# Another order for the state steps and the elementwise work in a chunked recurrence

## The diff under test

The text that sets the order of the steps in an iteration is replaced. The four S now stand among the P steps and the first four I steps, and the E steps stand one before each pair of the last eight I steps. The number of steps of each kind and what each step does stay as they are.

```diff
         for m in range(NCH):
-            text = ("P L IP L IP L IP L I E I S E I I E S I E I S I I S I" if m % 2 == 0 else
-                    "P IP IP IP E I I E I S E I S I E I S I I S I")
-            text = "S S S S" if m == NCH - 1 else "P IP IP IP I S I I S I I S I I S I" if m == NCH - 2 else text
+            text = ("P L S IP L IP S L IP S L I S E I I E I I E I I E I I" if m % 2 == 0 else
+                    "P S IP IP S IP S I S E I I E I I E I I E I I")
+            text = "S S S S" if m == NCH - 1 else "P S IP IP S IP S I S I I I I I I I I" if m == NCH - 2 else text
             chunk = {"P": m + 1, "I": m + 1, "S": m, "E": m + 2, "L": m + 2}
```

## The program it belongs to

```python
def step(state, inp):
    r_t, w_t, k_t, v_t, kk_t, a_t = inp
    sa = jnp.einsum('bhvk,bhk->bhv', state, -kk_t)
    state = (state * w_t[:, :, None, :]
             + sa[..., None] * (kk_t * a_t)[:, :, None, :]
             + v_t[..., None] * k_t[:, :, None, :])
    y_t = jnp.einsum('bhvk,bhk->bhv', state, r_t)
    return state, y_t
...
_, y = lax.scan(step, state0, (tm(r), tm(decay), tm(k), tm(v), tm(kk), tm(a)))
```

## Where the time went without the edit

| | |
|---|---|
| median of 3 executions | 3857.95 us (3854.82 to 3860.0) |
| profiled execution, its own time | 3858.69 us |
| its span in the profile | 3857.5 us |
| TensorE busy | 3038.1 us, 79% |
| VectorE busy | 1734.1 us, 45% |
| granted TensorE clock, mean | 0.873 of full |
| 64x64 products of the recurrence (L1738) | first at 1995.6, last at 2471.0 us |
| of these, TensorE busy | 304.8 us, idle just before them 120.6 us |

### Profiler output for the unedited kernel

The page is one execution under the profiler, slowest core; times in us unless marked ns, Lnnn a source line. Parts: engine busy times, 40 slices in busy tenths (PEclk is TensorE's granted clock), DMA queues, the critical chain, the costliest instruction groups (busy, mean ns, idle before and its releaser), DMA issues. The chain is left out here.

```text
span 3857.5 us, 49949 instructions
## 1 busy us (share of the span) xinstructions
PE 3038.1 (79%) x21040; PEld 2423.4 (63%) x21040; DVE 1734.1 (45%) x2873; ACT 1016.7 (26%) x1724; POOL 380.5 (10%) x322
## 2 busy tenths in 40 slices
PE   5968869499999995839967777777757788877776
PEld 4865637388888873628836666556645585545665
DVE  5125551633333335544446776543443326644343
ACT  3113443311111113331121211322322214452232
POOL 2001210300000001110012222110111100001011
PEclk7987979699999997869968898978878888988888
DMA  2100001111111110111100000111002110001101
GB/s 67 44 26 23 23 12 33 33 44 55 44 55 44 54 34 22 44 75 50 44 1 3 3 3 3 45 44 39 27 18 83 49 67 1 1 1 44 39 28 60
DMA packets 170000, 133.12 MB, mean 35 GB/s; under 512 B 5504, under 2 KB 162858, under 8 KB 168754
## 3 DMA queue, kind: packets, MB, share of 16 engines
q1 hardware_dynamic: 169778, 129.93, 10.8%
HBM read 116.25 MB, written 13.66 MB: 34 GB/s over the span
## 5 line engine op out<-in xcount | busy, mean ns | idle before, releaser
L658 PE MATMUL ps<-r,r 128*128 128x512 f32 (+1 forms) x2304 | 929.5, 403 | 257.5 <-DVE r L479 135.5
L659 PE MATMUL ps<-r,r 128*128 128x512 f32 (+1 forms) x2304 | 917.6, 398 | 0.0
L660 PE MATMUL ps<-r,r 128*128 128x512 f32 (+1 forms) x2304 | 916.6, 398 | 0.0
L658 PEld LDWEIGHTS ps<-r,r 128*128 128x128 f32 x2304 | 446.0, 194 | 402.3 <-issue 273.0
L660 PEld LDWEIGHTS ps<-r,r 128*128 128x128 f32 x2304 | 447.9, 194 | 94.2
L659 PEld LDWEIGHTS ps<-r,r 128*128 128x128 f32 x2304 | 449.0, 195 | 87.3
L640 DVE TENSOR_TENSOR r<-sb,r 128x1024 fp32r<-128x1024 f32 (+1 forms) x152 | 193.7, 1275 | 531.4 <-ACT r L632 522.0
L1738 PE MATMUL ps<-sb 64*64 64x64 f32 (+2 forms) x8832 | 304.8, 228 | 120.6 <-DVE sb L1988 29.9
L1738 PEld LDWEIGHTS ps<-sb 64*64 64x64 f32 (+1 forms) x8832 | 283.8, 138 | 149.8 <-issue 98.0
L632 ACT CAST r<-sb 128x1024 fp32r<-128x1024 f32 (+1 forms) x152 | 154.3, 1015 | 637.2 <-DMA sb<-in_a_w_in 216.8
L486 POOL TENSOR_TENSOR r<-sb,r 128x1024 fp32r<-128x1024 f32 (+1 forms) x53 | 147.2, 2789 | 1252.5 <-ACT r L466 1252.5
(11 more groups left out here) (247 smaller groups left out, 3713.2 us busy)
## 6 DMA issues: line engine op xcount, KB each, us to landing
sb<-in_a_w_in SPq DMA_DIRECT2D x29, 512.0 KB, 4.0
sb<-in_w_out SPq DMA_DIRECT2D x24, 512.0 KB, 4.0
sb<-in_w_ffn_gate SPq DMA_DIRECT2D x22, 512.0 KB, 4.1
sb<-in_w_ffn_up SPq DMA_DIRECT2D x22, 512.0 KB, 3.8
sb<-in_w_ffn_down SPq DMA_DIRECT2D x11, 1024.0 KB, 5.0
xs<-sb SPq DMA_DIRECT2D x2, 4096.0 KB, 14.5
sb<-xs SPq DMA_DIRECT2D x2, 4096.0 KB, 12.3
sb<-in_b_w_in SPq DMA_DIRECT2D x16, 512.0 KB, 3.9
```

The costliest lines, as they stand in the source:

```text
L658: pe.matmul(bank, self.hi[:, q, :], hi, start=(q == 0), stop=False)
L659: pe.matmul(bank, self.hi[:, q, :], lo, start=False, stop=False)
L660: ins = pe.matmul(bank, self.lo[:, q, :], hi, start=False, stop=(q == self.nk - 1))
```

## Timing with the edit

The kernel now needs 1.3% more time.

The changed kernel takes 3908.34 us, median of 4 executions (3904.49 to 3910.49), against 3856.39 us before on the same chip; the ratio is 1.0129, with a 95% interval of 1.0109 to 1.0149. That is 50 us by the ratio (the medians lie 52 us apart), above the forecast range.

What follows compares the result with a forecast made beforehand. The prediction took a per-chunk chain of inverse steps between TensorE and VectorE as the limit, neither engine full; odd +1.0 and even -0.4 us gave +0.6 per pair, seven pairs, +4 us: 3861 us, range 3842 to 3880.

Steps and rivals of the forecast that it cites:

- The end of the iteration: End of each iteration: without the output step, 2.3 us, the last inverse step leaves 0.75 us idle; gain 1.55 us per iteration.
- 0.6 us longer forecast: Whole pair of iterations: odd +1.0 us and even -0.4 us, summed to +0.6 us per pair.
- The first levels of odd iterations: Inverse steps one to five, odd iterations: three state steps, 4.6 us, join 3.9 us of matrix work; plus 3.1 us.
- the 8.5 us that the forecast has for a stretch bound by TensorE: Inverse steps one to five, odd iterations: the length once three state steps fall in, 8.5 us instead of 5.4.
- The head and first levels of even iterations: Early part of even iterations, 11.9 us: low-rank work leaves gaps for part of the state steps' 6.1 us; plus 1.6 us.
- the estimate of 4.5 us of idle time: Early part of even iterations: an estimated 4.5 us of idle time to take all 6.1 us of state steps.
- the collision for banks: Even iterations: state steps collide over banks 0, 1, 7, filling half the idle time; 2.3 us more per pair, 3878 us.
- The late levels: Late inverse levels, with one elementwise step per level and no state steps: should give back an estimated 0.5 us per iteration.

## Looking back

### Why the prediction was wrong

The forecast was 3861 us, 3842 to 3880; the kernel took 3908.34 us, 1.0129 times the time before. The main cause is that the change takes the four state steps of a chunk out of the late levels of the inverse and the end of the iteration and puts them into the head and the first levels. With these steps alone moved the kernel took 1.0147 times the time before, with the elementwise steps moved instead 1.0005 times. In what follows an iteration has four stretches: the head (masks of the chunk products), the first levels of the inverse (one and two), the late levels (three to five), and the end (rest step, fix step, start of the next products). The first levels grew by 5.9 us per pair of an even and an odd iteration, and the gain at the ends that was to pay for most of this did not come: in the late levels the state steps had been about half of TensorE's instructions (120 of 218 in an odd iteration); without them the clock falls to 1.2 GHz, and the end of each iteration, which is a chain through TensorE, runs at half speed in odd iterations and in part of the even ones. A second cause is that the output product of the state steps, now ahead of the decay scan in VectorE's order, holds up the scan and the mask that level 3 waits for. Keeping the clock up with unread products took the ratio from 1.0129 to 1.0086, doing the scan ahead of the output product took it to 1.0112, which by its interval cannot be told from the change, and both together to 1.0035. So 36 of the 50 us are these two costs together; the products, which did not hold the clock in every iteration, are worth 17 us alone, and 30 us once the scan is early.

- **The end of the iteration, forecast 1.55 us shorter: this step failed.** The sum had 0.75 us of new idle time in place of 2.3 us of output product. It priced the end by the matrix rate of the trace before, 0.032 us per instruction, read where the granted clock was 1.00, and had no term for what moving the state steps away does to that clock. Averaged over the iterations, the end went from 5.47 to 5.51 us (even) and from 5.39 to 6.27 us (odd), at mean clocks of 0.63 and 0.50 instead of 1.00. The shortening that was forecast is there once the clock is held: with the added unread products and the clock at 1.00, the end took 4.20 us, 1.2 us less than before. Measured against the forecast, the end costs 4.0 us more per pair of iterations, of the 5.8 us by which the whole pair missed (0.6 us longer forecast, 6.4 measured). The Trainium skill, in TensorE: Matmul & The Clock Gate, Part 1: The HAM clock gate, states that a gate sets the array's clock by how busy TensorE has recently been, at either 1.2 or 2.4 GHz. The trace agrees: TensorE's busy time in the late levels fell from 7.91 of 12.01 us to 3.90 of 9.86 us from an odd iteration of the kernel before to one of the kernel after, and the clock in the end behind them from 1.00 to 0.50.
- **The first levels of odd iterations, forecast 3.1 us longer: too low, 4.4 us.** That they would fill with matrix work was right: the records show 132 matrix instructions there in one odd iteration before and 276 in one after, 144 more, as forecast. The forecast read an iteration that ran at the upper clock. Against such a one (5.05 us, of them 3.49 busy) that of the kernel after is 5.4 us longer (10.41, of them 7.54 busy): 4.1 us of work and 1.3 us of idle time. The idle time is the hold-up on VectorE, which was overlooked: VectorE waits 1.49 us for the output product and then does four more instructions before the mask, while TensorE idles for 3.03 us. With the scan ahead of that wait the stretch was 1.3 us shorter on average, and 8.8 us in four of seven iterations, near the 8.5 us that the forecast has for a stretch bound by TensorE. The average grew by only 4.4 us because four of the seven stretches before ran at about 0.54 and took 6.6 us.
- **The head and first levels of even iterations, forecast 1.6 us longer: the number came out, partly by luck.** They went from 17.0 to 18.6 us on average. But five of the seven first levels before ran below the upper clock, and all seven after at 1.00, which the forecast did not consider. Against the two that ran at 1.00 before (15.7 us with the head, 4.4 of them idle), the growth is 2.9 us, and 2.9 us of idle time are left after. So the estimate of 4.5 us of idle time was good, but only a third of it was filled. Doing the scan early took 0.5 us off the first levels; whether the collision for banks that was named as the strongest way to a slower kernel accounts for any of the rest, no run shows.
- **The late levels, forecast 0.5 us shorter: about right on average, 0.3 us.** Odd ones lost 1.2 us, even ones gained 0.6 us. TensorE's clock does not set their length: holding it up left them at 9.8 us.

With the unread products and the early scan the kernel is still 0.35% slower than before, some 13 us. What is left is mostly the state steps in the first levels (per pair 4.1 us more there than before, against 1.4 us less at the ends and 0.9 less in the late levels), and a clock that still falls behind four of seven even iterations. No run isolates this remainder.

### What to carry to other kernels

Work that fills the waits of a chain can also keep TensorE's clock up for the links behind it: before it is moved away, ask how busy that leaves TensorE, and price what follows at both clock levels. Look at the clock of each stretch and not only at the mean, also in the kernel before: a stretch that is read in one iteration can be at the other level in the next. Work moved to a place where TensorE is already busy makes that place longer by about its own length (here 4.1 us of work, with 1.3 us of waiting on top). In an in-order queue, put what depends on nothing recent ahead of the wait for a long product.

### What the runs showed of the hardware

Adding matrix work made the kernel faster: 270 unread products (six in each of three gaps of fifteen chunks) took 17 us off, with intervals that just touch, and 30 us off with the scan early, with intervals far apart. One product of the summing step (L1860), 384 columns wide, took 0.91 us at the upper clock (with the unread products added) and 1.65 us at the lower (without them).

VectorE's two multiplications of an elementwise step (L1842, L1843) became much shorter in the change, though nothing in them was altered. First the kernel before (2010 to 2469 us), then the kernel after (2010 to 2510 us), by line; the columns are count, busy us, mean ns, idle before.

```profile
L1843 DVE TENSOR_TENSOR sb<-sb 128x384 f32<-128x384 f32 x15 | 18.2, 1215 | 0.0
L1799 POOL TENSOR_TENSOR sb<-sb 128x384 f32<-128x384 f32 x15 | 17.8, 1186 | 0.0
...
L1842 DVE TENSOR_TENSOR sb<-sb 128x384 f32<-128x384 f32 x15 | 14.0, 931 | 0.0
```

```profile
L1799 POOL TENSOR_TENSOR sb<-sb 128x384 f32<-128x384 f32 x15 | 13.3, 885 | 0.0
...
L1842 DVE TENSOR_TENSOR sb<-sb 128x384 f32<-128x384 f32 x15 | 10.1, 677 | 0.0
...
L1843 DVE TENSOR_TENSOR sb<-sb 128x384 f32<-128x384 f32 x15 | 8.8, 587 | 0.0
```

In the timeline before, such a pair runs at the same time as GpSimd's product L1799; after, GpSimd's product has started earlier and is nearly over. Where the two run together L1843 takes twice as long, and L1799 a third longer. It is the place of the elementwise steps that decides: with the state steps alone moved L1843 took 1216 ns on average, with the elementwise steps moved instead 588 ns. The Trainium skill, in SBUF — State Buffer, SBUF: two separate sides, states that a VectorE operation with two inputs from SBUF and a GpSimd operation that reads SBUF lock a shared pair of ports for the whole instruction. The trace agrees as far as 1215 against 587 ns. This gave back 13 us of VectorE's time over the recurrence. None of it need have reached the end time: with the elementwise steps moved and the state steps left in the late levels, L1842 and L1843 together were busy for 11 us less, and the kernel took 1.0005 times the time before.
